# Feed-forward down sums: from VectorE additions to ScalarE copies and accumulating transfers

### What is the reference?

```python
def swiglu(x, w_gate, w_up, w_down):
    return (jax.nn.silu(x @ w_gate) * (x @ w_up)) @ w_down

u = rmsnorm_2(h, ff1_pre_g[i])
h = h + 0.5 * rmsnorm_2(swiglu(u, ff1_w_gate[i], ff1_w_up[i], ff1_w_down[i]), ff1_post_g[i])
```

### Which lines change?

In the blocks 0 to 8 of both feed-forward parts VectorE no longer adds the down sums. ScalarE copies the two banks to one buffer, `down_copy` (128 partitions x 2 x 512 float32, 512 KB; it lies over constants that are not used any more), and raises `added`; GpSimd then issues a transfer that adds the buffer to the slice of `out2` (`accum_op=ALU.add`), and `down_kept` rises by 16 when it has landed. A copy waits until the transfer of the copy before it has landed. ScalarE makes the copies at fixed places between its splits of the weights. In blocks 9 and 10 VectorE adds as before, after all transfers have landed.

```diff
+        with nc.sbuf_tensor("down_copy", [P, NT, BW], F32) as down_copy:
+            pass
...
+        def kept_before(no):
+
+            return 4 * (FB - 2) * no
...
+            def keep_down_sums(no):
+
+                a0 = added_before(no)
+                for i in range(FB - 2):
+                    for j in range(4):
+                        pool.wait_ge(added, i * 4 + (a0 + j + 1))
+                        pool.dma_start(out2[:, :, j * BW:(j + 1) * BW], down_copy[:], accum_op=ALU.add).then_inc(down_kept, 16)
+
             nc.gpsimd.memset(out2, 0.0).then_inc(added, 2)
+            keep_down_sums(0)
...
             nc.gpsimd.memset(out2, 0.0).then_inc(added, 1)
+            keep_down_sums(1)
...
+                def down_copied(u, i, j):
+                    act.wait_ge(parts_used, u + (j + 1))
+                    if not isinstance(i, int) or i or j or no:
+                        act.wait_ge(down_kept, i * 64 + 16 * (kept_before(no) + j))
+                    bank = down_bank(i, j)
+                    nc.scalar.activation(down_copy[:], ps[:, bank:bank + 2, :], ACT.Copy).then_inc(added, 1)
+
                 def whole_block(i):
                     block_of_hidden(i)
                     u = i * 12 + (u0 + 8)
+                    down_copied(u + 8, i, 0)
                     splits(u + 11, 3, 1)
-                    pair_hi(u + 12, 0, sums_before(no, i + 1))
+                    down_copied(u + 8, i, 1)
+                    pair_hi(u + 12, 0, sums_before(no, i + 1), lambda: down_copied(u + 8, i, 2))
+                    down_copied(u + 8, i, 3)
...
                     splits(u + 11, 3, 1)
-                    down_added(u + 8, i, 0)
-                    down_added(u + 8, i, 1)
                     pair_plain_lo(0, n)
-                    down_added(u + 8, i, 2)
                     pair_sums(0, n)
                     sums_lo(n)
-                    down_added(u + 8, i, 3)
                     pair_lo(u + 12, 0, n)
                     hidden_lo(i + 1)
...
+                dve.wait_ge(down_kept, 16 * kept_before(no + 1))
```

More of the change, by code:

```diff
@@ L401, in build @@
             sem(n) for n in ("shared_products_done", "first_product_copied", "rests_summed", "rests_done", "gates_summed", "ups_summed"))
+        down_kept = sem("down_sums_kept")
         strict_landed, p_landed, mix_landed = sem("strict_landed"), sem("p_landed"), sem("mix_landed")
```

### What does the profiler show before the change?

How to read it: one execution, slowest core, us unless ns; L and a number is a source line. 1 busy time by engine, 2 the same in 40 slices (tenths; PEclk the granted TensorE clock), 3 DMA queues, 4 the chain that set the end, 5 groups by cost and what they waited for, 6 DMA issues and landing times.

```text
span 2803.9 us, 34346 instructions
## 1 busy us (share of the span) xinstructions
PE 2789.1 (99%) x13154; PEld 2329.8 (83%) x13154; DVE 2219.1 (79%) x2554; ACT 1485.1 (53%) x1747; POOL 14.5 (1%) x20
## 2 busy tenths in 40 slices
PE   9999999999999999999999999999999999999998
PEld 8888888888898888888888888888888888888887
DVE  6869757865565888889888877687799888889885
ACT  5544545554544555555455555755655555555564
POOL 0000000000000000000000000000000000000000
PEclk9999999999999999999999999999999999999999
DMA  7546355555545555655655558543665656565654
GB/s 250 202 155 199 112 182 190 186 189 180 165 150 197 196 193 197 206 199 199 202 196 194 196 165 270 177 160 125 204 200 189 203 187 208 197 204 198 204 187 158
DMA packets 276010, 530.71 MB, mean 189 GB/s; under 512 B 8769, under 2 KB 32465, under 8 KB 275393
## 3 DMA queue, kind: packets, MB, share of 16 engines
q1 hardware_dynamic: 274864, 527.01, 56.6%
q0 software_dynamic: 752, 2.04, 0.2%
q10 hardware_dynamic: 288, 0.20, 0.0%
HBM read 527.12 MB, written 2.10 MB: 189 GB/s over the span
## 4 chain that ended last, share of the span: by engine, by line
PE 97%; DVE 1%; DMA 0%; ACT 0%; issue 0%; SPq 0%; DVEq 0%; ACTq 0%
PE ps L817 19%; PE ps L818 19%; PE ps L820 17%; PE ps L1373 10%; PE ps L1375 9%; PE ps L1374 9%; PE ps L826 2%; PE ps L902 1%; PE ps L901 1%; PE ps L900 1%; PE ps L845 1%; PE ps L846 1%; PE ps L850 1%; PE ps L1081 1%; PE ps L1367 1%; PE ps L1061 1%
## 5 line engine op out<-in xcount | busy, mean ns | idle before, releaser
L2450 DVE TENSOR_TENSOR w_lo<-raw,w_hi 128x2048 fp32r<-128x2048 f32 (+4 forms) x301 | 663.0, 2206 | 193.9 <-ACT w_hi L1683 193.1
L1683 ACT ACTIVATE w_hi<-raw 128x2048 fp32r<-128x2048 f32 (+4 forms) x301 | 555.1, 1849 | 259.5 <-DMA raw<-in_ff_w_down 107.4
L817 PE MATMUL ps<-w_hi,x_hi 128*128 128x512 f32 (+4 forms) x1760 | 679.1, 386 | 1.7 <-ACT z L1716 0.7
L818 PE MATMUL ps<-w_lo,x_hi 128*128 128x512 f32 (+4 forms) x1760 | 669.5, 380 | 0.0
L820 PE MATMUL ps<-w_hi,x_lo 128*128 128x512 f32 (+4 forms) x1536 | 582.7, 379 | 0.0
L817 PEld LDWEIGHTS ps<-w_hi,x_hi 128*128 128x128 f32 x1760 | 330.7, 188 | 62.6 <-issue 2.3
L818 PEld LDWEIGHTS ps<-w_lo,x_hi 128*128 128x128 f32 x1760 | 330.9, 188 | 58.6
L820 PEld LDWEIGHTS ps<-w_hi,x_lo 128*128 128x128 f32 x1536 | 288.4, 188 | 53.3
L2217 ACT ACTIVATE w_hi<-raw 128x1024 fp32r<-128x1024 f32 x156 | 164.9, 1061 | 278.4 <-DMA raw<-in_ff_w_up 144.7
L1373 PE MATMUL ps<-w_hi,x_hi 128*128 128x512 f32 x780 | 305.4, 392 | 0.1
L1375 PE MATMUL ps<-w_hi,x_lo 128*128 128x512 f32 x780 | 303.8, 389 | 0.0
(11 more groups left out here) (486 smaller groups left out, 4019.4 us busy)
## 6 DMA issues: line engine op xcount, KB each, us to landing
raw<-in_w_in SPq DMA_DIRECT2D x139, 1024.0 KB, 5.1
raw<-in_ff_w_gate SPq DMA_DIRECT2D x88, 1024.0 KB, 5.2
raw<-in_ff_w_up SPq DMA_DIRECT2D x88, 1024.0 KB, 5.3
raw<-in_ff_w_down SPq DMA_DIRECT2D x88, 1024.0 KB, 5.1
raw<-in_w_out SPq DMA_DIRECT2D x45, 1024.0 KB, 5.2
raw<-in_w_ple_gate SPq DMA_DIRECT2D x16, 1024.0 KB, 5.0
raw<-in_w_in SPq DMA_DIRECT2D x8, 696.0 KB, 4.3
raw<-in_w_in SPq DMA_DIRECT2D x8, 520.0 KB, 3.8
```

Of the source, the lines that this page charges most:

```text
L817: nc.tensor.matmul(o, x[0][:, k0 + c, s], hi[:, c, 0:width], start=first and c == 0, stop=False)
L818: nc.tensor.matmul(o, x[0][:, k0 + c, s], lo[:, c, 0:width], start=False, stop=False)
L1683: nc.scalar.activation(landed_part(w_hi, u, j), landed_part(raw, u, j), ACT.Copy).then_inc(hi_ready, 1)
L2450: V.tensor_tensor(landed_part(w_lo, u, j), landed_part(raw, u, j), landed_part(w_hi, u, j).bitcast(F32), ALU.subtract).then_inc(parts_read ...
```

### What were the times without the change?

| | |
|---|---|
| time, median of 2 runs | 2806.14 us (2805.48 to 2806.81) |
| span of the profiled execution | 2803.9 us |
| busy: TensorE matmul, VectorE, ScalarE, GpSimd | 2789.1, 2219.1, 1485.1, 14.5 us |
| down additions (L3326, VectorE) | x86, median 1214 ns |
| DMA, mean over the span | 189 GB/s |
| packets on GpSimd's queue | 752, 2.04 MB |

### What was expected?

TensorE was taken to bound the feed-forward stage, with nothing gained from relieving VectorE. A fourth copy 6.8 us late in 18 blocks adds 122 us: 2806 + 122 = 2928 us, between 2840 and 3065.

### Did it help?

New time over old: 1.0532, so slower.

The changed kernel takes 2955.12 us (median, 2953.34 to 2956.90) against 2806.14 us: slower, ratio 1.0532 with a 95% interval of 1.0502 to 1.0563. The forecast was 2928 us, between 2840 and 3065.

The account below looks back on a forecast made before the run.

Parts of the forecast that it names:

- Nothing to gain: Feed-forward window: TensorE is busy 569.93 of 570 us, so taking additions from VectorE gives back next to nothing.
- The limit of 19.8 us: End of a block: TensorE needs the fourth bank pair near 1285.0, 19.8 us after the first down unit.
- The round trip: Single copy buffer: copy, issue, accumulating transfer and landing take about 8.5 us; the fourth copy ends after 26.6 us.
- A plain GpSimd transfer of 512 KB: Part of the round trip: 4.6 us for 256 KB plus 1.1 us for the larger size, about 5.7 us.
- The addition: Part of the round trip: reading the destination as well adds an estimated 1.1 to 2.2 us per transfer.
- The idle time: Fourth copy 6.8 us too late in each of eighteen feed-forward blocks, 122 us in all.
- The other side: Accumulating transfer lands in about 5 us, round trip near 6.2, time stays 2806 us; within 2% had chance 0.19.

### Why was the prediction right, and where its sizes were off?

**The main cause.** The down sums of a block pass through one buffer, and each copy waits until the transfer before it has landed and been added. The chain of copy, issue and accumulating transfer took 24.8 us for three round trips in one block, so that the fourth copy came too late for TensorE, which writes that copy's banks next. TensorE waited 110.2 us for copies, and behind these waits it ran at half clock for some 4 us each; its busy time grew by 39.6 us. With the copies alone and no transfers the kernel took 2803.59 us against 2804.41 before; with a second buffer in one of the two feed-forward parts it took 2880.08, half of the loss gone, and TensorE waited for no copy in that part. Two buffers in both parts were not run.

**Nothing to gain.** The prediction said that relieving VectorE gives back next to nothing, because TensorE was busy 569.93 of 570 us in that stage. VectorE lost 75 us of work, and the kernel with copies and no transfers is at a ratio of 0.9995 (0.9986 to 1.0005). This held.

**The limit of 19.8 us.** The prediction put the time from the end of the first down unit to the point where TensorE needs the fourth copy at 19.8 us. In the kernel with copies alone that is 19.8 us again, counted from the start of the first copy. This held. So did the remark that VectorE only just met the limit: in the kernel before, its fourth addition ended at 1284.67, 0.1 us before the product that writes these banks:

```profile
1283.45 1.22 DVE L3326 TENSOR_TENSOR z<-z,ps 128x1024 f32<-128x1024 f32 x1
...
1284.79 0.49 PE L1373 MATMUL ps<-w_hi,x_hi 128*128 128x512 f32 x1
```

**The round trip.** The prediction put it at 8.5 us three times, 25.5 us; measured were 7.9, 7.2 and 9.7, in all 24.8. The sum held, its terms less so. A plain GpSimd transfer of 512 KB had been put at 5.7 us, from transfers that read or write HBM; here it stays inside SBUF, and with the addition taken out it landed after a median of 4.1. The addition had been put at 1.1 to 2.2 us, without a row named for it; it costs 1.8 at the median (5.9 against 4.1), 1.9 for the fourth transfer of one block (5.0 against 3.1) and 1.1 for the first (6.6 against 5.5). These times run from the start of GpSimd's instruction, which itself grew from 0.72 to 1.18 us. The three transfers in the chain took 6.6, 5.9 and 8.3 us, on average 6.9 and not the median. That a plain transfer put too high and a third transfer that was slow nearly cancel is luck. The Trainium skill's "DMA: Bandwidth & Descriptors", section "Anatomy of one DMA — SWDGE (gpsimd) path", gives a fixed part of about 2.0 us and the bytes at 436 GB/s, by which 512 KB would be an estimated 3.2 us. The plain transfer agrees where it landed fastest (3.1 us) and not at the median of 4.1 us, so the measurement decides. With the addition the fastest landing was 5.0 us.

**The idle time.** Predicted were 6.8 us a block, 122 us in all. TensorE's idle time grew by 111.3 us, 6.2 us for each of the 18 blocks. The term was about a tenth too large.

**The term that was missing.** The prediction counted only the wait. After a wait of 5.76 us the granted clock stood at 0.50, 1.2 GHz, and the next matmuls came 0.43 us apart for 4 us; TensorE's busy time grew by 39.6 us for the same matmuls. When the wait was filled with 24 matmuls whose result is not used, the clock stayed at 1.00 and the time fell by 32.9 us to 2922.24. This term is why the time lies above the forecast: 111.3 + 39.6 = 150.9 us, which is the growth of the span. The wait, put 11 us too high, hid a part of it. The Trainium skill's "TensorE: Matmul & The Clock Gate", section "What's actually happening", says that "the default state is throttled, and activity releases the throttle"; the trace agrees, with 0.50 behind the idle stretch and 1.00 some 4 us into the work.

**The other side.** The strongest way to no change was a transfer that costs no more than a plain one, with the time at 2806 us. With plain transfers in the same places, which overwrite the output rows and do not add, the kernel took 2827.45 us, a ratio of 1.0087: within 2%, but not free. What that sentence missed is that the fourth copy stands 7.3 us behind the third in ScalarE's own order, so the third copy has only 0.6 us to be late, and it was 1.5 late.

**What stays open.** The third transfer of a block took longest (8.3 us, beside 6.6, 5.9 and 5.0 for the others). It was issued 0.24 us after a 1 MB weight load, and the fourth, with no load issued until 8 us after it, was the fastest; these loads also landed later (6.3 us, before 5.3). The other runs agree: with two buffers the third transfer came 1.28 us after such a load and landed after 6.7 us, and the plain one came 2.8 us after it and landed after 3.6. This fits a competition for the DMA engines, but no run moved the loads themselves, so the cause is not shown.

### What carries over to other kernels?

Work taken from an engine that is not the limit was worth nothing here (75 us of VectorE's), but the new path still has to meet the moment at which the limiting engine needs the buffer back: work out the round trip of a single staging buffer (copy, issue, landing) against the spacing of its uses, and give it a second buffer if the trip is longer. An addition made by a transfer is in the middle of that trip; here it cost 1.8 us more at the median than a plain transfer of 512 KB. A wait of several microseconds in TensorE should be counted with what the clock does behind it, here 2.2 us a block on top of 6.2.

### What did the runs show of the hardware that had not been expected?

- An idle stretch of 5.76 us was followed by some 4 us at half clock (0.50); the longer busy time was about a quarter of the whole loss (39.6 of 150.9 us), and TensorE work without use in the stretch prevented nearly all of it (4.0 us were left).
- Accumulating transfers of 512 KB inside SBUF landed after 5.0 to 9.4 us (median 5.9), plain ones in the same places after 3.1 to 6.0 (median 4.1).
- With a second buffer, the first feed-forward part ran at 230 GB/s of DMA traffic (199 before) without a wait of TensorE for a copy, although single transfers were slower than with one buffer (median 6.4 us, 5.9 in the second part).
